# A transformer step on one core: four of the six query and key tiles, not two, are multiplied before their input is normed

### What is the reference?

```python
def adaln(x, g, shift, scale):
    return rmsnorm(x, g) * (1 + scale) + shift
...
hl = adaln(xl, norm1_g[layer], ml[0], ml[1])
...
z = h @ w_in
r_p, k_p, v_p, q, kd, vd = jnp.split(z, ...)
yc, s_f, s_b = rwkv_time_mix(h, r_p, k_p, v_p, s0_f, s0_b, *cp)
q = rmsnorm(q.reshape(bsz, n, D_HEADS, HEAD_DIM), q_g)
kd = rmsnorm(kd.reshape(bsz, n, D_KV_HEADS, HEAD_DIM), k_g)
...
dh = token_shift_delta(h)          # in rwkv_time_mix
xw = h + dh * mu_wag[0]            # and two more mixtures, xa and xg
```

### Which lines change?

The four tiles 0 to 3 (both keys and two of the four queries) now multiply the stream, and only tiles 4 and 5 multiply h. On PE the sums over the keys' heads, `key_sums(0)` and `key_sums(1)`, now stand behind tile 2 and behind tile 3. DVE calls `scaled_key` four times: behind chunks 1 and 5 of `scaled_h`, and two times behind the low parts. ACT calls `shifted_key` four times; for the two queries it multiplies by the norm's gain in an instruction of its own (`query_scaled`). The loads of `rope` and the caches go behind all that. The two regions of `hrs` are exchanged, so that the first to be written no longer lies on `xa_hi`.

```diff
+        hrs = hrs[::-1]
...
+            def xa_tile(j):
+                take_parts(pe, base, j // 2, j % 2)
+                product_of_parts(base, j % 2, range(KD), KD, xa_hi, xa_lo, XA_HALVES).then_inc(product, 1)
+
             def squared(j):
-                pe.wait_ge(drained[j % 2], base + j // 2 + 2)
+                pe.wait_ge(keys_squared, j + 1)
...
             first_product(pe, base, KD, xa_hi, xa_lo, chunk_of_xa(pe, 1), XA_HALVES)
-            take_parts(pe, base, 0, 1)
-            product_of_parts(base, 1, range(KD), KD, xa_hi, xa_lo, XA_HALVES).then_inc(product, 1)
-            take_parts(pe, base, 1, 0)
+            xa_tile(1)
+            xa_tile(2)
+            key_sums(0)
+            xa_tile(3)
+            key_sums(1)
+            take_parts(pe, base, 2, 0)
             for kk in range(KD):
                 chunk_of_h(pe, 1)(kk)
                 last = product_of_parts(base, 0, [kk], KD, h1_hi, h1_lo)
             last.then_inc(product, 1)
-            key_sums(0)
-            tile(3)
-            key_sums(1)
-            tile(4)
             query_sums(0)
             tile(5)
             query_sums(1)
...
-                nc.scalar.activation(hsq[j], qk[:, n, :], ACT.Square).then_inc(keys_squared, 1)
+                if j >= 2:
+                    act.wait_ge(hsum_ready, j - 1)
+                nc.scalar.activation(hsq[j % 2], qk[:, n, :], ACT.Square).then_inc(keys_squared, 1)
+                if j >= 2:
+                    act.wait_ge(keys_squared, j + 1)
+                    nc.scalar.activation(qk[:, n, :], qk[:, n, :], ACT.Identity, scale=pcol("qk_g", n)).then_inc(query_scaled, 1)
...
             shifted_key(0)
             shifted_key(1)
+            tile_hi(act, base, 2, 0)
+            key_root(0)
+            shifted_key(2)
+            tile_hi(act, base, 2, 1)
+            key_root(1)
+            shifted_key(3)
+
             for name, dst in (("rope", rope), ("cache_k", ck), ("cache_v", cv)):
                 act.dma_start(dst, io[name]).then_inc(loaded, 16)
-            key_root(0)
-            evict(2)
-            tile_hi(act, base, 2, 0)
-            key_root(1)
-            evict(3)
-            tile_hi(act, base, 2, 1)
             evict(4)
             evict(5)
...
             def scaled_key(j):
-                have(dve, cd["qk"], 0, j)
-                nc.vector.tensor_copy(shift_of[:, j, :], ps[:, 2 * j, 0:2])
+                i, s = j // 2, j % 2
+                have(dve, cd["qk"], i, s)
+                if i:
+                    dve.wait_ge(key_ready, j - 1)
+                nc.vector.tensor_copy(shift_of[:, s, :], ps[:, 2 * s, 0:2])
...
             for k in range(KD):
                 scaled_h(k)
-                if k == 1:
-                    scaled_key(0)
+                if k in (1, 5):
+                    scaled_key(k // 4)
             source_lo(dve, "dve", 2 * KD, h, h1_hi, h1_lo, range(BY_POOL, KD))
-            scaled_key(1)
+            scaled_key(2)
+            scaled_key(3)
```

### Where does the old version spend its time?

One profiled execution on the slowest core, in us unless ns is written; L12 is line 12 of the kernel. 1 busy time (PEld: TensorE's weight loads), 2 busy tenths in 40 slices (PEclk: granted clock), 3 DMA queues, 4 the chain that ended last, 5 costly groups with the idle time before them and its releaser, 6 DMA issues.

```text
span 1998.6 us, 43869 instructions
## 1 busy us (share of the span) xinstructions
PE 1884.6 (94%) x18252; PEld 1730.5 (87%) x18252; DVE 1061.9 (53%) x1864; ACT 768.8 (38%) x1216; POOL 598.1 (30%) x327
## 2 busy tenths in 40 slices
PE   6899899999999998999998998989799999999996
PEld 3765699999999998878877887878699999999996
DVE  4497755442144547947566666666455443144423
ACT  4111335552155435237454232323144553145521
POOL 2300153444244445211111111111044444344442
PEclk8999899999999999899998999999899999999998
DMA  8666332222122221120110000000022222122221
GB/s 346 269 263 231 133 131 80 74 81 73 67 73 73 89 69 42 51 75 33 43 60 2 3 3 3 3 3 3 7 74 74 73 73 87 61 74 73 81 77 62
DMA packets 35344, 159.67 MB, mean 80 GB/s; under 512 B 3936, under 2 KB 4448, under 8 KB 28560
## 3 DMA queue, kind: packets, MB, share of 16 engines
q1 hardware_dynamic: 32832, 152.02, 20.9%
q10 hardware_dynamic: 1872, 3.61, 0.5%
q0 software_dynamic: 512, 2.13, 0.3%
HBM read 154.73 MB, written 3.01 MB: 79 GB/s over the span
## 4 chain that ended last, share of the span: by engine, by line
PE 83%; DVE 7%; ACT 3%; issue 3%; POOL 2%; DMA 2%; SPq 0%; DVEq 0%; PEldq 0%; POOLq 0%; ACTq 0%; PEld 0%
PE ps L220 18%; PE ps L222 18%; PE ps L221 18%; PE ps L1931 10%; PE ps L1970 2%; PE ps L706 2%; PE ps L696 2%; PE ps L1910 2%; PE ps L366 2%; DMA arena<-in_mod_w 2%; PE ps L1506 1%; PE ps L1227 1%; PE ps L1508 1%; PE ps L1507 1%; PE ps L2054 1%
## 5 line engine op out<-in xcount | busy, mean ns | idle before, releaser
L259 POOL TENSOR_TENSOR w_lo<-wslot,w_hi 128x1024 fp32r<-128x1024 f32 x130 | 319.7, 2460 | 690.5 <-ACT w_hi L254 690.5
L220 PE MATMUL ps<-xa_hi,w_hi 128*128 128x322 f32 (+1 forms) x1440 | 446.1, 310 | 0.0
L222 PE MATMUL ps<-xa_hi,w_lo 128*128 128x322 f32 (+1 forms) x1440 | 446.0, 310 | 0.0
L221 PE MATMUL ps<-xa_lo,w_hi 128*128 128x322 f32 (+1 forms) x1440 | 444.9, 309 | 0.0
L220 PEld LDWEIGHTS ps<-xa_hi,w_hi 128*128 128x128 f32 x1440 | 271.8, 189 | 0.2
L254 ACT ACTIVATE w_hi<-wslot 128x1024 fp32r<-128x1024 f32 x130 | 138.1, 1062 | 347.2 <-PE ps L222 289.8
L221 PEld LDWEIGHTS ps<-xa_lo,w_hi 128*128 128x128 f32 x1440 | 271.3, 188 | 0.2
L222 PEld LDWEIGHTS ps<-xa_hi,w_lo 128*128 128x128 f32 x1440 | 271.2, 188 | 0.0
L1931 PE MATMUL ps<-arena 64*64 64x64 f32 (+2 forms) x5760 | 243.3, 238 | 15.0 <-DVE arena L2238 12.6
L1931 PEld LDWEIGHTS ps<-arena 64*64 64x64 f32 x5760 | 214.5, 136 | 31.4 <-DVE arena L2238 16.7
L220 PE MATMUL ps<-hid_hi,d_hi 128*128 128x320 f32 x704 | 218.0, 310 | 3.9 <-POOL hid_lo L1106 3.9
(11 more groups left out here) (214 smaller groups left out, 3315.8 us busy)
## 6 DMA issues: line engine op xcount, KB each, us to landing
arena<-in_mod_w SPq DMA_DIRECT2D x48, 1024.0 KB, 7.1
wslot<-in_ffn_up SPq DMA_DIRECT2D x88, 512.0 KB, 3.5
wslot<-in_ffn_down SPq DMA_DIRECT2D x32, 704.0 KB, 4.0
wslot<-in_cd_w SPq DMA_DIRECT2D x22, 512.0 KB, 3.5
wslot<-in_w_out SPq DMA_DIRECT2D x16, 512.0 KB, 3.5
wslot<-in_ab_w SPq DMA_DIRECT2D x12, 512.0 KB, 8.1
x<-in_x_fm SPq DMA_DIRECT2D x2, 1280.0 KB, 7.3
out_y<-arena ACTq DMA_DIRECT2D x8, 320.0 KB, 2.4
```

Of the source, the lines that this page charges most:

```text
L220: nc.tensor.matmul(out, wh[:, m], hi[:, kk, t], start=(kk == 0), stop=False)
L221: nc.tensor.matmul(out, wh[:, m], lo[:, kk, t], start=False, stop=False)
L222: last = nc.tensor.matmul(out, wl[:, m], hi[:, kk, t], start=False, stop=(kk == k_all - 1))
L259: pool.tensor_tensor(wl[:, :], wslot[:, s, 0:tile_cols[base]], wh[:, :], ALU.subtract).then_inc(lo_ready, 1)
```

### How fast was the old version?

| | |
|---|---|
| median of 3 runs | 1999.68 us (1998.92 to 2001.86) |
| the profiled execution's own time | 2000.47 us |
| its span | 1998.6 us |
| mean granted clock of TensorE | 0.974 |
| PE busy | 1884.6 us, 94% of the span |
| DVE, ACT, POOL busy | 53%, 38%, 30% |
| HBM read | 154.73 MB, mean 79 GB/s |

### What happened to the run time?

Run time stayed within half a per cent, up by 0.45%.

The changed kernel takes 2008.09 us, the median of 6 runs (2007.02 to 2010.17); the kernel before takes 1999.38 us over 6 runs. The ratio is 1.0045, with a 95% interval of 1.0035 to 1.0055: 8.7 us slower, by the interval 7 to 11. The two profiled executions took 2000.47 and 2007.02 us, 6.6 us apart, with spans of 1998.6 and 2005.2; the traces account for those 6.6.

The account below looks back on a forecast made before the run. PE, busy 94%, was the bound, with DVE's thread only 1.8 us short of it. lora(0) 5.4 us later plus 1.4 at half clock, 6.8 on 2000.47, gave 2007.3; less 0.8 for the median, 2006.5 us, range 2002.8 to 2010.

Parts of the forecast that it names:

- PE's wait for ACT's square: PE, at key_sums(0) behind tile 2: waits 8.9 us for the first key's square, until 800.35, and restarts at half clock.
- tile 3 ends: PE, tile 3 from 802.6, partly at half clock: ends at 810.1 to 811.3, taken as 810.7; scaled_key(3) and dh wait.
- first mixture, without POOL: DVE, first mixture: 6.45 us with POOL idle instead of 10.53, a stall of 4.1 us less.
- POOL's low half of tile 5 costs DVE: DVE and POOL near 812: one waits for the other; DVE loses 0.9 to 2.3 us, taken as 2.2.
- DVE's thread from tile 3's end to the second norm: DVE, from the copy of scaled_key(3) to the second key's norm: 34.0 - 4.1 + 2.2 = 32.1 us, ending at 842.9.
- PE ready behind the last sums: PE, second half of its work: done at 830.5, 5.4 us earlier than 835.9, worth nothing since turned(1) waits for DVE.
- `turned(1)` at half clock, to the start of `lora(0)`: PE, behind the second norm at 842.9: one turned at half clock takes 1.7 us, the other being done by then.
- `lora(0)` starts: PE, first LoRA product: starts at 844.6 against 839.23 before, 5.4 us later.
- `lora(0)`, to the next `turned`: PE, first LoRA product: 8.77 us before, plus 0.7 to 2.1 us for starting at half clock, taken as 1.4.
- `scaled_key(1)` behind chunk 5: DVE, about 792.6: takes 0.9 us where DVE would wait for POOL anyway; cost taken as nothing, at most 0.9 us.
- The clock behind the second wait: PE, from lora(0)'s start: full clock back at 846.0 to 848.7, so 1.4 to 4.1 us at half clock.
- a gain: Rival that PE's gain decides: PE ready 5.4 us earlier, time 1994.3 us if DVE's thread kept up; chance 0.05.

Follow-up runs that it names:

- e3: Changed kernel with both sums over the keys' heads behind tile 3 on PE; 2004.09 us, ratio to the kernel before 1.0017.
- e1: Changed kernel with the first key's norm on DVE moved between scaled_key(2) and scaled_key(3); 2001.11 us, ratio to the kernel before 1.0001.
- e2: Changed kernel with 6 more f32 matmuls on PE behind the last query sums, result unread; 2007.48 us, ratio to the kernel before 1.0032.
- f3: Kernel before, with both key norms ahead of dh on DVE and nothing else of the change; 1997.63 us, ratio 0.9985.
- f1: Changed kernel with both key norms ahead of dh on DVE, around scaled_key(3); 1995.02 us, ratio to the kernel before 0.9975.
- f4: Changed kernel, first norm before scaled_key(3), each LoRA product ahead of two turned() on PE, mixed(1), mixed(2) ahead of rotations on DVE; 1994.46 us, ratio to before 0.9971.
- g2: Changed kernel with only tile 2 as query tile from the stream, tile 3 multiplying h, both norms behind scaled_key(2); 1995.20 us, ratio to before 0.9968.
- f2: f1 with tile 3's weights split behind chunk 1, key sums behind tile 3, both norms behind scaled_key(3); 1993.82 us, ratio to the kernel before 0.9968.
- g1: f2 with f4's orders: only the first norm ahead of dh, LoRA products before turned(), mixtures before rotations; 1991.89 us, ratio to the kernel before 0.9960.
- g3: Kernel before, with LoRA products ahead of the two turned() on PE and mixed(1), mixed(2) ahead of the rotations on DVE; 2000.86 us, ratio 1.0000.

### Why was the prediction right?

The mechanism was the one forecast: DVE's thread behind tile 3, and not PE's own work, sets the time. The size fits too, 6.8 us forecast, 6.5 in the stage of the trace and 8.7 between the medians, inside the stated range; that the sum came so near is in part luck, as below. Term by term:

| step | forecast | trace after |
|---|---|---|
| tile 2 ends | 791.5 | 791.4 |
| PE's wait for ACT's square | 8.9 | 8.99 |
| tile 3 starts | 802.6 | 802.2 |
| tile 3 ends | 810.7 (810.1 to 811.3) | 810.9 |
| first mixture, without POOL | 6.45 | 6.46 |
| POOL's low half of tile 5 costs DVE | 2.2 | 2.1 (2.23 less the 0.16 of such a copy) |
| DVE's thread from tile 3's end to the second norm | 32.1, to 842.9 | 811.06 to 843.07, 32.0 |
| PE ready behind the last sums | 830.5 | 830.6 |
| `turned(1)` at half clock, to the start of `lora(0)` | 1.7 | 1.9 |
| `lora(0)` starts | 844.6 | 845.0 |
| `lora(0)`, to the next `turned` | 10.2 | 9.2 |
| sum | 6.8 | 6.5 |

*The wait moved as said.* The sums over the first key's heads waited for a square that nothing brought forward, and tile 3 behind them ended at 811, where tile 2, the last that the gap holds, ended at 791.4. e3 shows that its end counts, e1 that the length of DVE's thread behind it does, and e2 that PE's own work at the end of the stage does not.

*`scaled_key(1)` behind chunk 5 cost nothing.* Its three products took 0.94 us beside POOL's chunk (792.18 to 793.92), and the next two-input instruction of DVE waited for POOL's end anyway (793.38, 0.69 instead of 0.34 us). By the Trainium skill's rule ("SBUF — State Buffer", Who interferes with whom) an instruction with at most one SBUF input takes no part in the exclusion, unless it runs in one of the modes that use both ports; the trace agrees for these three, 0.94 us with POOL at work as without (800.01). The prediction left the exception out, and the trace has it: what lost the 2.1 us to POOL was no two-input instruction, as the prediction had it, but the copy at 817.79. The price was the same, as it ends with POOL's tile either way.

*The clock behind the second wait was mis-sized, and other terms made up for it.* The full clock came back 4.7 us after 800.36 (at 805.1), between the two returns of the earlier trace rows, and 3.0 us after 843.12 (at 846.1), just under the lower of them. So `lora(0)` ran at half clock for 1.1 us instead of the 1.4 to 4.1 that the prediction had. Against its 8.77 us before, it lasted 0.4 us longer (9.17, from 844.99 to 854.16), under the term's lower bound of 0.7; it had been taken at 1.4. On the other side `lora(0)` began 5.8 us later, where 5.4 was forecast. These make 6.2; the stage also began 0.13 us earlier, and what stands behind `lora(0)` took 0.17 us longer (30.55 against 30.38), which gives the 6.5.

*What the prediction did not see.* It counted the weight tiles on POOL as a stall of DVE, and took PE's wait of 2.37 us for one of them as given. f3 shows that the same exclusion also made PE wait in the kernel before: 2.37 us at 815.73 and the half clock behind it, 4.0 us in all with no query tile moved to the stream. The change got rid of that wait too, by moving tile 4's low half to 803, and it is the larger part of the 5.3 us by which PE was ready earlier (830.6 against 835.86); the prediction had that sum right without this reason. It also held a gain for unlikely on the ground that the first square comes late. For the order that the change has, e3 bears it out: tile 3's end counts, and it hangs on that square. But in f1, f4 and g2 that wait is there in full and the kernels are 5 to 6 us faster than before; so the late square alone did not stand against a gain, but together with DVE's order.

*What stays open.* The medians lie 2 us further apart than the traces. The interval (7 to 11) begins just above the 6.6 us of the profiled pair. e2, whose stage is as long as the changed kernel's, came out at a ratio of 1.0032, 6.4 us, against a larger set of runs of the kernel before; that speaks for 6.5 us and for chance in the rest, but no run here settles it. Nor does one say why the clock behind the last sums was full in f1, f4 and g2 and fell in the kernel before, f2, f3, g1 and g3; it is worth up to 1.7 us of a stage.

### What carries over to other kernels?

When a product is brought forward to fill a gap on one engine, look at what its end releases on the others and how long that thread is: here PE was ready 5.3 us earlier, and the thread behind the moved product began 11 us late with 1.8 us to spare. Before filling a gap, ask whether the order behind it is the better lever: two norms moved ahead of a long two-input stretch were worth 4 us with no tile moved at all, and on top of them the two tiles took another 2.8 us off the stage, where without them they had added 6.5. Where you can, put work of GpSimd that reads SBUF beside a reciprocal of VectorE, not beside a long instruction with two inputs, and see to it that it ends before the next of those begins.

### What did the runs show of the hardware?

A copy of 2 elements per partition on DVE (line 1364, out of SBUF, one input) took 2.23 us because POOL's subtraction of 1024 columns ran at the time; the 15 copies behind it took 0.16 us each. It waited until POOL had ended (817.79 to 820.02, POOL until 820.00). I had thought that only the next long two-input instruction would be held. The Trainium skill ("SBUF — State Buffer", Who interferes with whom) names copies among the instructions that can take the shared pair, and the trace agrees. POOL's record begins at 812.25, 0.04 us ahead of line 1361 (812.29), and yet line 1361 took its usual 5.47 us and POOL was the one held; starts on POOL are too rough in the profile to say which came first.

A reciprocal of 640 columns on DVE (4.15 us) and a weight tile's subtraction on POOL (2.38 to 2.42 us) ran beside each other in e1, f1 and f3 without a loss for either. The two-input instruction behind the reciprocal took longer where POOL was still at work: the norm's product took 1.19 us instead of 0.88 in f3, and 2.43 us in f2, where POOL's tile began at 810.11, just before it (810.77).
